# A hybrid attention and MoE layer: the router's buffers are moved, the expert ring is filled with sixteen pieces of six fixed experts, and the groups come in a new order

**Trace summary.** One profiled execution on the slowest core, in us unless ns is written; L12 is line 12 of the kernel. 1 busy time (PEld: TensorE's weight loads), 2 busy tenths in 40 slices (PEclk: granted clock), 3 DMA queues, 4 the chain that ended last, 5 costly groups with the idle time before them and its releaser, 6 DMA issues.

```text
span 834.0 us, 15933 instructions
## 1 busy us (share of the span) xinstructions
PE 761.6 (91%) x4977; PEld 473.2 (57%) x4977; DVE 363.0 (44%) x977; ACT 226.8 (27%) x421; POOL 49.6 (6%) x217
## 2 busy tenths in 40 slices
PE   6699999789799798999999999799979999999974
PEld 3299986545769475544554445354434554455433
DVE  1463436523521383444444434345433444444426
ACT  2443425214311322221222222122211222122213
POOL 3000011310002200000000000000000000000023
PEclk9699998858569899999999999999989999999987
DMA  9965454726051706999999985999999999989971
GB/s 355 368 171 201 162 195 160 299 106 265 1 226 77 302 1 277 427 425 351 424 426 427 426 351 202 426 426 426 392 400 426 426 425 393 425 331 375 383 274 57
DMA packets 47185, 254.54 MB, mean 305 GB/s; under 512 B 9344, under 2 KB 9680, under 8 KB 19072
## 3 DMA queue, kind: packets, MB, share of 16 engines
q1 hardware_dynamic: 43616, 248.70, 73.7%
q10 hardware_dynamic: 2752, 3.32, 1.2%
q0 software_dynamic: 736, 1.52, 0.5%
HBM read 250.86 MB, written 2.67 MB: 304 GB/s over the span
## 4 chain that ended last, share of the span: by engine, by line
PE 79%; DMA 12%; DVE 4%; issue 2%; ACT 1%; SPq 1%; DVEq 0%; ACTq 0%
PE psum L1209 21%; DMA expert_w<-in_w_exp_up 10%; PE psum L904 10%; PE psum L1245 9%; PE psum L1176 7%; PE psum L1096 4%; PE psum L1190 3%; PE psum L1191 3%; PE psum L1183 2%; PE psum L1124 2%; PE psum L871 2%; PE psum L1114 1%; DMA ring<-in_w_ada 1%; PE psum L1231 1%; PE psum L1052 1%
## 5 line engine op out<-in xcount | busy, mean ns | idle before, releaser
L1209 PE MATMUL psum<-expert_w,xg 128*32 128x512 f32 (+1 forms) x1344 | 202.7, 609 | 21.7 <-DMA expert_w<-in_w_exp_up 20.2
L1209 PEld LDWEIGHTS psum<-expert_w,xg 128*32 128x32 f32 (+1 forms) x1344 | 60.2, 121 | 161.5 <-issue 159.9
L1664 DVE TENSOR_TENSOR acc<-psum,acc 128x288 f32<-128x288 f32 x224 | 97.1, 454 | 65.9 <-PE psum L1191 64.7
L1245 PE MATMUL psum<-expert_w,hidT 128*32 128x512 f32 (+1 forms) x672 | 102.1, 596 | 0.0
L1678 DVE TENSOR_TENSOR hid<-psum,silg 128x256 f32<-128x256 f32 x28 | 11.9, 425 | 165.0 <-ACT silg L680 165.0
L1176 PE MATMUL psum<-h2hl,sel 128*128 128x512 f32 x290 | 76.4, 393 | 0.5 <-ACT acc L662 0.5
L1190 PE MATMUL psum<-comb,yhi 128*128 128x288 f32 x224 | 74.3, 340 | 0.0
L1191 PE MATMUL psum<-comb,ylo 128*128 128x288 f32 x224 | 64.5, 295 | 0.0
L680 ACT ACTIVATE silg<-psum 128x256 f32<-128x256 f32 x28 | 10.8, 385 | 189.9 <-PE psum L1209 189.9
L1245 PEld LDWEIGHTS psum<-expert_w,hidT 128*32 128x32 f32 (+1 forms) x672 | 28.0, 118 | 53.8 <-issue 53.8
L1190 PEld LDWEIGHTS psum<-comb,yhi 128*128 128x128 f32 x224 | 42.5, 190 | 25.5 <-issue 23.1
(11 more groups left out here) (353 smaller groups left out, 971.2 us busy)
## 6 DMA issues: line engine op xcount, KB each, us to landing
expert_w<-in_w_exp_up SPq DMA_DIRECT2D x64, 1024.0 KB, 14.6
expert_w<-in_w_exp_down SPq DMA_DIRECT2D x64, 1024.0 KB, 15.2
expert_w<-in_w_exp_gate SPq DMA_DIRECT2D x64, 1024.0 KB, 14.2
ring<-in_w_ada SPq DMA_DIRECT2D x24, 1024.0 KB, 7.2
pair<-in_w_in SPq DMA_DIRECT2D x6, 2048.0 KB, 10.2
pair<-in_w_out SPq DMA_DIRECT2D x2, 2048.0 KB, 9.6
x_tok<-in_x_prompt SPq DMA_DIRECT2D x2, 512.0 KB, 4.4
cacheK<-in_cache_fox_k ACTq DMA_DIRECT2D x1, 1024.0 KB, 5.6
```

The lines of the kernel that those rows point to most:

```text
L1209: last = mm(bank[3][at:at + w, :].rearrange("p (g n) -> p g n", g=2), xg[:, k, at:at + w], expert_w[:, q:q + 2, DE * k:DE * k + DE], start ...
L1245: last = mm(bank[4 + half][at:at + w, :], hidT[:, i, at:at + w], expert_w[:, slot_of(g, DOWN, x), o:o + 512], start=i == 0, stop=i == 1, t ...
L1664: dve.tensor_tensor(acc[:, k, :], bank[6 + k % 2][:, 0:N], acc[:, k, :], ALU.add).then_inc(s["acc_ok"], 1)
```

**Starting point.**

| what | before |
|---|---|
| median of 3 runs | 833.74 us (833.69 to 836.08) |
| the profiled execution, its own time | 835.75 us |
| the profiled execution, span | 834.0 us |
| TensorE busy | 761.6 us, 91% of the span |
| HBM read | 250.86 MB |
| first L1209 starts | 324.05 us |
| last L1209 starts | 796.78 us |
| blocks (ScalarE's L680, one in each) | 28 |
| TensorE idle ahead of L1209 for a DMA | 20.2 us in 6 waits |

**Computes.**

```python
def route(t, w_router, b_router):
    scores = jax.nn.sigmoid((t @ w_router).astype(jnp.float32))
    ...                                    # top 4 of 8 groups, then top 8 experts
    return idx, w

def block(acc, xs):                        # for each expert e and its tokens
    tok, w, e = xs
    xb = t[tok]
    yb = (jax.nn.silu(xb @ w_gate[e]) * (xb @ w_up[e])) @ w_down[e]
    return acc.at[tok].add((yb * w[:, None]).astype(acc.dtype)), None

shared = (jax.nn.silu(t @ w_sh_gate) * (t @ w_sh_up)) @ w_sh_down
```

**Patch.** Four fixed experts become six, which fill three groups of shape PP; the first 16 of their 18 pieces are loaded without the router's table. The router's buffers leave slots 12 to 15 for the buffers of the expert stage (xs, xg, hid, yhi, ylo and others), and the shared expert's weights move from slots 6 to 8 to slots 13 to 15. The loads of experts 0 and 1's down pieces go out ahead of the output projection. A down piece leads only where a gate and up pair would otherwise begin in slot 15, not in each group whose first piece has an odd number. The order of shapes and ranks is new.

```diff
-SHAPES = ("PP PP Pqq Pqq PP Pqq X qqqq X Pqq PP qqqq PP X Pqq Pqq Hq PP PP "
-          "Pqq PP X Hq PP Hq Pqq qqqq").split()
-EARLY = 4
+SHAPES = ("PP PP PP qqqq Pqq Hq X qqqq PP PP PP PP Hq PP PP qqqq X Pqq PP "
+          "Pqq Hq Pqq PP Pqq X Hq qqqq").split()
+EARLY = 6
...
-    SHARED = FRONT
+    SHARED = NSLOT - 3
...
     def pieces_of(g):
-        experts = range(len(SHAPES[g]))
-        lead = first_piece(g) % 2
-        return ([(DOWN, x) for x in experts[:lead]] + [(what, x) for x in experts for what in (GATE, UP)]
-                + [(DOWN, x) for x in experts[lead:]])
+        gates, downs, out = list(range(len(SHAPES[g]))), list(range(len(SHAPES[g]))), []
+        while gates or downs:
+            if gates and (first_piece(g) + len(out)) % NSLOT < NSLOT - 1:
+                out += [(GATE, gates[0]), (UP, gates.pop(0))]
+            else:
+                out.append((DOWN, downs.pop(0)))
+        return out
...
-        sp.wait_ge(s["mT_ps"], KC)
-        sp.wait_ge(s["kv_out"], 96)
-        sp.wait_ge(s["st_out"], 64)
-        sp.wait_ge(s["f_out"], 32)
...
-        early(3, UP, DOWN)
+        sp.wait_ge(s["w_used"], 3 * KC)
+        early(0, DOWN)
+        early(1, DOWN)
+        sp.wait_ge(s["mT_ps"], KC)
+        sp.wait_ge(s["kv_out"], 96)
+        sp.wait_ge(s["f_out"], 32)
+        shared(0, w_sh_gate, KC)
+        shared(1, w_sh_up, KC)
+        shared(2, w_sh_down, 2)
+        for e in (2, 3):
+            early(e, GATE, UP)
         early(2, DOWN)
+        early(3, DOWN)
+        early(4, GATE)
         sp.wait_ge(s["mix_ps"], KC)
-        for e in range(2):
-            early(e, GATE, UP, DOWN)
+        for e in (0, 1):
+            early(e, GATE, UP)
+        sp.wait_ge(s["gu_ps"], 4)
+        early(4, UP)
+        early(5, GATE)
         sp.wait_ge(s["dn_ps"], KC)
-        early(2, GATE, UP)
-        early(3, GATE)
+        early(5, UP)
         sp.wait_ge(s["table_ok"], 1)
...
+        act.wait_ge(s["st_out"], 64)
         for k in range(KC):
             act.wait_ge(s["x1_ok"], k + 1)
             act.activation(sq1[:, k, :], xT[:, k, :], ACT.Square).then_inc(s["x2_sq"], 1)
...
+        dve.wait_ge(s["dn_ps"], KC)
         dve.memset(comb[:, :].bitcast(F32), 0.0).then_inc(s["comb_ok"], 1)
         dve.memset(yhi[:, :, :].bitcast(F32), 0.0)
         dve.memset(ylo[:, :, :].bitcast(F32), 0.0).then_inc(s["ylo_ok"], 1)
```

More of the change, by code:

```diff
@@ L48 @@
 WIDTH = {"q": 32, "P": 64, "H": 96, "X": 128}
-SHAPES = ("PP PP Pqq Pqq PP Pqq X qqqq X Pqq PP qqqq PP X Pqq Pqq Hq PP PP "
-          "Pqq PP X Hq PP Hq Pqq qqqq").split()
-EARLY = 4
-RANKS = (0, 1, 2, 3,
[3 rows of a table removed]
+SHAPES = ("PP PP PP qqqq Pqq Hq X qqqq PP PP PP PP Hq PP PP qqqq X Pqq PP "
+          "Pqq Hq Pqq PP Pqq X Hq qqqq").split()
+EARLY = 6
+RANKS = (0, 1, 2, 3, 4, 5,
[3 rows of a table added]
 WIDTHS = [[WIDTH[x] for x in shape] for shape in SHAPES]
@@ L134, in layer @@
     qA = sb("qA", [FD + 2, FH, N])
-    sq1 = sb_at("sq1", [P, KC, N], F32, place["at"])
     kA = sb("kA", [FD + 2, FH, N])
@@ L176, in layer @@
     assert place["at"] <= nc.sbuf_usable_end, (place["at"], nc.sbuf_usable_end)
[L179 to L183, removed]
+    place["at"] = RING + 8192 * NSLOT
+    posm = sb("posm", [P, 3, E + 2])
+    wslot = sb("wslot", [P, 3, E + 2])
+    iota = sb("iota", [P, NIOTA])
+    table = sb("table", [1, 2 * GROUPS_MOE + LANES * (GROUPS_MOE + 2)], I32)
+    h2hl = sb("h2hl", [P, 5, KC, P], F32R)
+    yout = sb_at("yout", [P, 3, D], F32, place["at"] - 4 * 5 * D)
+    junk2 = sb_at("junk2", [P, 3, 512], F32, place["at"] - 4 * 2 * D)
+    g_row = sb_at("g_row", [P, D], F32, RING)
+    iota_i = sb_at("iota_i", [P, NIOTA], I32, place["at"] - 4 * D)
+    r_a, r_b, r_c = (sb_at(f"r_{x}", [P, 3 * E], F32, place["at"] + 12 * E * i) for i, x in enumerate("abc"))
+    sel = sb("sel", [P, 3, P], F32R)
+    wp = sb("wp", [P, 3, LANES])
+    selw = sb("selw", [P, 3, P])
+    comb = sb("comb", [P, N], F32R)
+    ws = sb("ws", [P, 1])
+    h2T = sb_at("h2T", [P, KC, N], F32, place["at"])
+    sq1 = sb_at("sq1", [P, KC, N], F32, place["at"])
+    xs = sb("xs", [P, KC, P])
+    xg = sb("xg", [P, KC, P])
+    silg = sb("silg", [P, DE])
+    hid = sb("hid", [P, DE])
+    actT = sb_at("actT", [P, 2, N], F32, place["at"])
+    sil = sb_at("sil", [P, 2, N], F32, place["at"] + 8 * N)
+    scoreT = sb_at("scoreT", [E, N], F32, place["at"] + 8 * N)
+    hidT = sb("hidT", [P, 2, P])
+    yhi = sb("yhi", [P, KC, P], F32R)
+    route = place["at"]
+    ylo = sb("ylo", [P, KC, P], F32R)
+    ssqT = sb("ssqT", [P, 2, 3])
+    biasT = sb("biasT", [P, 3])
+    rstdT = sb("rstdT", [P, 3])
+    assert place["at"] <= nc.sbuf_usable_end, (place["at"], nc.sbuf_usable_end)
+    place["at"] = route
     sc = sb("sc", [P, 3, E])
@@ L188, in layer @@
     t8 = sb("t8", [P, 3, 8])
-    r_a = sb("r_a", [P, 3 * E])
-    r_b = sb("r_b", [P, 3 * E])
-    r_c = sb("r_c", [P, 3 * E])
     r_n = sb("r_n", [P, 3])
@@ L194, in layer @@
     wrt = sb("wrt", [P, 3, E])
-    iota_i = sb("iota_i", [P, NIOTA], I32)
     mcount = sb("mcount", [1, GROUPS_MOE])
@@ L207, in layer @@
     scaled = sb("scaled", [1, LANES * GROUPS_MOE])
[L208 to L213, removed]
-    iota = sb("iota", [P, NIOTA])
-    table = sb("table", [1, 2 * GROUPS_MOE + LANES * (GROUPS_MOE + 2)], I32)
-    h2hl = sb("h2hl", [P, 5, KC, P], F32R)
-    yout = sb_at("yout", [P, 3, D], F32, place["at"] - 4 * 5 * D)
-    junk2 = sb_at("junk2", [P, 3, 512], F32, place["at"] - 4 * 2 * D)
[L219 to L236, removed]
     assert place["at"] <= nc.sbuf_usable_end, (place["at"], nc.sbuf_usable_end)
@@ L462, in _, with shared @@
                 sp.dma_start(pastf[:, :, :], cache_fox_logf[0, 0].rearrange("(j p) h -> p j h", p=P)).then_inc(s["cache_in"], 16)
-        sp.wait_ge(s["mT_ps"], KC)
-        sp.wait_ge(s["kv_out"], 96)
-        sp.wait_ge(s["st_out"], 64)
-        sp.wait_ge(s["f_out"], 32)
-        for q, w, k in ((0, w_sh_gate, KC), (1, w_sh_up, KC), (2, w_sh_down, 2)):
+        def shared(q, w, k):
             sp.dma_start(ring[SHARED + q][:, :], w[0].rearrange("(p k) n -> p (k n)", k=k)).then_inc(ring_in[SHARED + q], 16)
@@ L497, in group_loads @@
                 n = first_piece(g) + m
[L498 to L503, removed]
+                if n < NSLOT:
+                    continue
+                h, kind = held[n - NSLOT]
+                if before != (h, kind == DOWN):
+                    further, first = group_blocks(sp, h, h)
+                    sp.wait_ge(s["yd_ps" if kind == DOWN else "pgu_ps"], sp.snap(first + further + 1))
+                    before = (h, kind == DOWN)
                 expert_piece(n % NSLOT, es[x], what)
@@ L822, in _ @@
         pool.wait_ge(s["rt_zeros"], 7)
+        pool.wait_ge(s["ssq_ps"], 2)
         pool.iota(iota_i[:, :], pattern=[[1, NIOTA]], base=0, channel_multiplier=0).then_inc(s["iota_ok"], 1)
@@ L831, in _ @@
         pool.wait_ge(s["iota_ok"], 4)
-        pool.wait_ge(s["ssq_ps"], 2)
         pool.memset(h2hl[:, 4, :, :].bitcast(F32), 0.0).then_inc(s["iota_ok"], 1)
```

**Effect.** The kernel now needs 2.6% less time.

| what | before | after |
|---|---|---|
| median | 834.27 us (4 runs, 833.69 to 836.08) | 811.86 us (4 runs, 810.05 to 813.38) |
| ratio | | 0.974 (95% interval 0.9709 to 0.977) |
| profiled execution, its own time | 835.75 us | 813.38 us |
| profiled execution, span | 834.0 us | 811.6 us |
| first gate and up matmuls start | 324.05 us | 323.71 us |

The change is faster by 22.4 us. All of it lies behind 324 us, in the expert stage, which these lines of the profile after show. First the waits of TensorE from 240 us on (total us, times, longest); L1222 is what L1209 was.

What follows compares the result with a forecast made beforehand. From 324 us TensorE bounds the kernel, with loads almost as close. 28 blocks of 16.62 us put the last start at 772.8, with 2 us of waits 775; then 37.2 less some 2 us gives 810 us, range 804 to 818.

Steps and rivals of the forecast that it cites:

- a block without waits: Expert stage from 324 us: TensorE bounds, loads almost as close; a block that waits for nothing takes 16.62 us.
- The 6.9 pieces and 16.9 us of loads: Expert stage: pieces of an average group, at 2.46 us each, and the load time they want.
- the example: Last group: its piece took a leading down piece's slot, freed only at 790.57 us, and landed 6 us later.
- the large groups that came when the ring was behind: Expert stage: the change takes these away, one of three things removed; no separate size given.
- the third thing: Queue behind the table: the change takes away the load of four more pieces there, about 10 us of queue.
- The sum: Last of 28 blocks starts at 324.05 + 27 x 16.62 = 772.8, with waits 775; then the end part, giving 810 us.
- the ninth: Expert stage: the only group whose pieces arrive after its turn, late by 1 to 2 us.
- the term of 2 us: Expert stage: waits added to the last block's start, moving it from 772.8 to 775 us.
- the last part: From the last block's start to the end: 37.2 us before, less some 2 us for the better clock.
- the stage before 324 us: Ahead of the expert stage: expected unchanged, as the moved waits end before what they hold up.
- The rival: Expert stage: fixed experts 4 and 5 hold over 64 tokens each, two further blocks of 16.62 us, 843 us; slower 0.03.

**Why the prediction was right, and where it was not.**

The prediction was 810 us (804 to 818) and the kernel took 811.86. The main cause of the gain is that loads no longer wait so long for ring slots: the new rule for leading down pieces and the new order of the groups together, without anything else of the change, brought the kernel from 832.97 us, measured beside it, to 813.23 us, and TensorE's waits for pieces from 20.2 to 3.7 us. The whole change has 3.3 us of waits.

- It said that TensorE and the loads run almost level behind 324 us, and that a block without waits takes 16.62 us. Right: 27 of them make 448.7 us, and the changed kernel took 453.3 us from the first block to the last. The 6.9 pieces and 16.9 us of loads that it set beside a block are the share of one of the 28 blocks (192/28), not of a group as it says; a group, of which there are 27, has 7.1 pieces on average, 17.5 us.
- It said that the waits came from ring slots that came free late, and took for its example the last wait, whose piece had the slot of a leading down piece. Right in the main: with the new rule alone on the kernel before, the load that the last block waits for was let go at 774.54 us, at the end of the gate and up matmuls, instead of at 790.57, at the end of the block, and the whole kernel took 823.82 us against 832.97. But the example isn't pure. A wait of 2.8 of the 6.3 us stayed, and in the kernel before the piece ahead, which the last block needs too, landed only at 793.0 us. Nor is every wait a leading piece's: the one of 4.8 us at the thirteenth block stayed at 4.6.
- It said that the new order takes away the large groups that came when the ring was behind. Right: with the new order alone the kernel took 821.23 us, and its longest wait was 2.9 us instead of 6.3; the wait of 4.8 us that the rule alone had left was gone. How much of the whole is the order's own stays open, as it also puts a leading down piece into 6 groups where the old order had 12.
- It said that loading four more pieces early takes away about 10 us of queue, and counted this as the third thing that the change brings. This step failed. With rule and order but without the early pieces and the moved buffers the stage took 453.5 us from first to last block, with the whole change 453.3, and the whole change with those four pieces put back behind the table took 451.8 us (809.76 us in all); the 1.5 us less is the clock behind one wait, as the waits themselves were 3.3 us in both. The four pieces are 10 us of loads, but a full ring can't be filled further: in the changed kernel the queue stood half idle at 320 to 340 us (DMA share 0.51), while without the early pieces it ran at 1.01 and had caught up before the first block that waits. The sum was not harmed, since it was made of blocks and waits and had no term for these pieces.
- It said that all but one group get their pieces in time, and that the ninth is late by 1 to 2 us. Nearly right: the ninth waited 2.9 us, and the sixth 0.4, so the term of 2 us was 3.3. The ninth block's last piece was issued at 440.45 us, when the slot of a down piece came free at the end of the seventh block, and took 19.30 us behind the pieces ahead of it in the queue.
- It took the last part as 37.2 us less some 2 for the better clock, 35 us. It took 34.6, of which 1.8 us less are the last block's gate and up matmuls (6.87 instead of 8.70 us). The clock also cost 1.3 us behind the ninth block's wait, which the sum didn't have. That and the 1.3 us more of waits put the last block's start at 777.0 instead of 775 us, and the profiled execution's span at 811.6 instead of 810. What it added up is a span, but it gave the sum as the kernel's time, which is 1.8 us longer (813.38 us for that execution). That execution was the slowest of the four, so it is luck that the median of the times, 811.86 us, lies hardly further from 810 than the span does.
- It expected the stage before 324 us unchanged in spite of the new waits there. Right: the first block started at 323.71 us instead of 324.05.
- The rival, two further blocks because fixed experts 4 and 5 are large, did not come: 28 blocks in both kernels.

How the clock enters is seen in windows of the kernel before, around its last wait (window, length, busy time of the engines with TensorE first, granted clock, DMA share, GB/s):

```profile
786.00:790.00 4.00, 4.00 (x40) 1.64 (x38) 2.84 (x10) 1.07 (x2) 0.00 (x0) 1.00 1.02 428
790.00:797.00 7.00, 0.72 (x12) 0.21 (x8) 1.86 (x5) 1.11 (x1) 0.00 (x0) 0.73 0.91 308
797.00:801.00 4.00, 4.00 (x24) 0.84 (x20) 0.00 (x0) 0.00 (x0) 0.00 (x0) 0.61 1.01 416
801.00:805.00 4.00, 4.00 (x44) 1.10 (x36) 0.00 (x0) 0.00 (x0) 0.00 (x0) 1.00 1.01 428
```

TensorE had been busy at the full 2.4 GHz; it idled for 6.3 us, and the first 4 us of its next matmuls had a granted clock of 0.61, mostly the 1.2 GHz level, so they took 8.70 us where 7.0 is usual. So the long waits of the kernel before (4.8, 5.6 and 6.3 us) cost more than their own length, and ending them paid back more than the 16.9 us by which the waits fell from first to last (20.2 to 3.3 us). The Trainium skill says in "TensorE: Matmul & The Clock Gate", section "What's actually happening", that the array's clock is held down by default and that sustained activity releases it, to one of two levels; the fall after the idle stretch and the return while it worked agree.

Why a late slot is dear also shows in the load itself: issued when its slot came free at 790.57 us, it landed 5.98 us later, and TensorE idled all the while, where in a full queue a piece costs 2.46 us. For the first 2.5 us of it, up to 793.0, the piece ahead was still under way. The Trainium skill's "DMA: Bandwidth & Descriptors", section "Anatomy of one DMA — SWDGE (gpsimd) path", gives a fixed part of about 2.0 us a transfer beside its bytes at 436 GB/s; for 1.049 MB that makes an estimate of 4.4 us by that page. The rows here, for loads issued from SyncE, have 4.8 us as the shortest in the kernel before; the measurement decides. The 5.98 us can't be set against the estimate, as they hold the end of another piece.

**What to carry to other kernels.**

In a ring of buffers ask of each load not when it is issued but which use of the slot's last holder lets it go: a piece that is used first in its group should follow one that is used early. A misplaced piece in 12 of the 27 groups (the new rule leaves 2) cost this kernel about 10 us (10.4 of the stage, some 9 of the whole). Prefetching ahead of a stage gives nothing where the queue catches up before the first block that waits; look whether the queue idles right after the prefetch, and take that as a sign that the ring, not the start, is the limit. Two remedies for the same waits nearly add up as far as they take away different ones (the rule alone took 10.4 us off the stage, the order alone 10.7, both together 19.3), so try each alone before you keep the costlier third.

**What the runs showed of the hardware.**

- A wait of 1.7 us before a block left the clock at 1.00 and its matmuls at 7.07 us (new order alone, at 698.72 us); after one of 2.9 us they took 8.61 us (the changed kernel, ninth block) and 8.77 us (new order alone, sixth block), with 0.61 granted in the changed kernel's first 4 us, and after one of 2.8 us 8.77 us (new rule alone, last block). But the stage can't be reckoned from the length of a wait alone: in the changed kernel with four pieces late the ninth block followed a wait of 2.7 us and its gate and up matmuls took 7.09 us.
- The start of the expert stage moved between 320.95 and 324.49 us in six profiled executions whose code ahead of it differs little or not at all. In the earliest the granted clock was 0.93 in the first 100 us and 0.94 at 240 to 325 us, against 0.91 in both stretches in the latest. This spread is as large as the differences between the three fastest kernels (rule and order together 813.23 us, the whole change 811.86, the whole with four pieces late 809.76), so their order by median says nothing; the stage from first to last block is what tells them apart. Why the clock differed stays open.
